# Two transformer blocks in one kernel: the fourth weight granule's low part between the two sums of squares, and the second sum inside that granule

### What is the reference?

```
def rmsnorm(x, g):
    return x * rsqrt(mean(x * x, axis=-1) + eps) * g

for l in range(2):                                # first block
    x = x + 0.5 * rmsnorm(swiglu(rmsnorm(x, g1), gate, up, down), g2)
    x = x + rmsnorm(token_mixing(rmsnorm(x, g3), w_in, ..., w_out), g4)
    x = x + 0.5 * rmsnorm(swiglu(rmsnorm(x, g5), gate, up, down), g6)
for l in range(2):                                # second block, x with 16 meta tokens ahead
    h = mixer_sublayer(h, ..., w_in, ..., w_out)
    z = causal_depthwise_conv(rms_norm(h, g) @ w_up, conv_w)    # three taps
    h = h + rms_norm((silu(z[:, :FF]) * z[:, FF:]) @ w_down, g7)
```

### Which lines change?

In the second block the sum of squares is written beside the tiles of the first two pairs of banks (`spare`), as two matmuls of half the columns, where it took a bank of its own. So the third granule is whole before the fourth in F2, and no tile waits for the logarithm. `pe_first` issues the first sum after the third granule; the second sum is issued in the middle of the fourth granule, in all stages. VectorE makes the fourth granule's low part between its two sums of x in all stages; before, it came after both (F1, F2), or GpSimd made it (M1, M2). In M1 the first step of attention takes eight tiles where it took six.

```diff
         for i in range(4):
-            steps[4 * p + i].tiles = tiles[6 * i:6 * i + 6]
+            n = ([0, 8, 14, 19, 24] if p == 0 else [0, 6, 12, 18, 24])[i:i + 2]
+            steps[4 * p + i].tiles = tiles[n[0]:n[1]]
...
+        def spare(g, h):
+
+            w = IN[g][h][1]
+            return ps[:, 2 * h:2 * h + 2, w:w + w // 2]
...
-            pe.matmul(ps[:, sum_bank(g, f"pre {h}"), 0:w], ones[:, 0:P], y[:, 0, c0:c0 + w],
-                      start=True, stop=True).then_inc(e.norm_sums, 1)
+            if KIND[g][1] == "1":
+                pe.matmul(ps[:, sum_bank(g, f"pre {h}"), 0:w], ones[:, 0:P], y[:, 0, c0:c0 + w],
+                          start=True, stop=True).then_inc(e.norm_sums, 1)
+                return
+            for i in range(2):
+                ins = pe.matmul(spare(g, h)[:, i, :], ones[:, 0:P], y[:, 0, c0 + i * (w // 2):c0 + (i + 1) * (w // 2)],
+                                start=True, stop=True)
+            ins.then_inc(e.norm_sums, 1)
...
-                if h == 1:
-                    pe_pre_sum(pe, g, 0)
                 for t in tiles[2][half:]:
                     ins = tile(h, 2, t)
-                if h == 1:
-                    pe_pre_sum(pe, g, 1)
-            for h in range(2):
-                if rest:
-                    pe.wait_ge(e.norm_log, pre(g, h))
-                for t in rest:
-                    ins = tile(h, 2, t)
             ins.then_inc(b.s.granules_done, 1)
+            pe_pre_sum(pe, g, 0)
...
             if nxt is not None:
-                for h in range(2):
-                    dve_x_sum(dve, g + 1, h, ch)
+                dve_x_sum(dve, g + 1, 0, ch)
+                fourth_lo(dve, g + 1)
+                dve_x_sum(dve, g + 1, 1, ch)
...
             for o in range(2):
+                if o == 1 and between is not None:
+                    between()
...
-            if b.conv:
-                tiles[2], rest = tiles[2][0::2], tiles[2][1::2]
-            pe_first(pe, b, g, f.gb(l), tiles, rest)
-            pe_up_granule(pe, b, l, f, 0, 3)
+            pe_first(pe, b, g, f.gb(l), tiles)
+            pe_up_granule(pe, b, l, f, 0, 3, lambda: pe_pre_sum(pe, g, 1))
...
                 if st.sc == 0:
-                    for part in st.parts:
-                        fill(part)
+                    fill(st.tiles[:4])
+                    pe_pre_sum(pe, sub, 1)
+                    fill(st.tiles[4:])
...
-            for g in range(3, 26):
-                split_lo(pool, b1, mgb(l) + g, g % 2, handover=(g == 3))
+            for g in range(4, 26):
+                split_lo(pool, b1, mgb(l) + g, g % 2, handover=(g == 4))
...
-            for h, (t0, w) in enumerate(halves(b)):
-                pe.wait_ge(e.norm_log, pre(sub, h))
...
+            for g in range(3, 8):
                 for t in range(8):
+                    if g == 3 and t == 4:
+                        pe_pre_sum(pe, sub, 1)
                     gtile(g, t)
```

More of the change, by code:

```diff
@@ L169, in schedule1 @@
     for st in steps:
-        st.parts = [st.tiles[0:2], st.tiles[2:4], st.tiles[4:6]]
+        st.parts = [st.tiles[0:2], st.tiles[2:4], st.tiles[4:]]
         st.done_in = [[g for g, t in part if t == 7] for part in st.parts]
@@ L638, in sum_bank @@
             n = {"post 1": 0, "pre 0": 1, "pre 1": 2}[what]
-            return {"F1": (1, 3, 1), "M1": (6, 4, 6), "M2": (6, 6, 7), "F2": (6, 6, 7), None: (4, 4, 4)}[
+            return {"F1": (1, 3, 1), "M1": (6, 4, 6), "M2": (1,), "F2": (1,), None: (4,)}[
                 KIND[g] if g < NSTAGES else None][n]
+        def spare(g, h):
+            w = IN[g][h][1]
+            return ps[:, 2 * h:2 * h + 2, w:w + w // 2]
         def ycols(g, h):
@@ L672, in pe_pre_sum, with pe_first @@
                 pe.wait_ge(e.norm_log, post(g - 1, 1))
-            pe.matmul(ps[:, sum_bank(g, f"pre {h}"), 0:w], ones[:, 0:P], y[:, 0, c0:c0 + w],
-                      start=True, stop=True).then_inc(e.norm_sums, 1)
-        def pe_first(pe, b, g, gb, tiles, rest=()):
+            if KIND[g][1] == "1":
[6 more added lines that the diff above has]
+            ins.then_inc(e.norm_sums, 1)
+        def pe_first(pe, b, g, gb, tiles):
             def view(bank, h, apart=False):
@@ L719, in pe_first @@
                     tile(h, 2, t)
-                if h == 1:
-                    pe_pre_sum(pe, g, 0)
                 for t in tiles[2][half:]:
                     ins = tile(h, 2, t)
-                if h == 1:
-                    pe_pre_sum(pe, g, 1)
-            for h in range(2):
-                if rest:
-                    pe.wait_ge(e.norm_log, pre(g, h))
-                for t in rest:
-                    ins = tile(h, 2, t)
             ins.then_inc(b.s.granules_done, 1)
+            pe_pre_sum(pe, g, 0)
         def act_norm(act, idx, bank, dst):
-            w = dst.shape[1]
             act.wait_ge(e.norm_sums, idx)
-            act.activation(dst, ps[:, bank, 0:w], ACT.Ln, bias=eps[:, :], scale=1.0 / D).then_inc(e.norm_log, 1)
+            src, log = (ps[:, bank, 0:dst.shape[1]], dst) if isinstance(bank, int) else (
+                bank, dst.rearrange("p (a t) -> p a t", a=2))
+            act.activation(log, src, ACT.Ln, bias=eps[:, :], scale=1.0 / D).then_inc(e.norm_log, 1)
             act.wait_ge(e.norm_log, idx)
@@ L747, in act_pre_norm @@
             t0, w = IN[g][h]
-            act_norm(act, pre(g, h), sum_bank(g, f"pre {h}"), r[:, t0:t0 + w])
+            act_norm(act, pre(g, h), sum_bank(g, f"pre {h}") if KIND[g][1] == "1" else spare(g, h), r[:, t0:t0 + w])
         def act_x_hi(act, g, col, h, p):
@@ L917, in sp_ffn, with pe_up_granule @@
                     load_raw(sp, b, f.gb(l) + UP_GRAN + 6 * m + q, q % 2, src, (k, PAIR))
-        def pe_up_granule(pe, b, l, f, i, q):
+        def pe_up_granule(pe, b, l, f, i, q, between=None):
             g = f.gb(l) + 4 * i + q
@@ L1008, in pe_ffn @@
                       for kk in range(4) for o in range(2)] for q in range(3)]
-            rest = []
-            if b.conv:
-                tiles[2], rest = tiles[2][0::2], tiles[2][1::2]
-            pe_first(pe, b, g, f.gb(l), tiles, rest)
-            pe_up_granule(pe, b, l, f, 0, 3)
+            pe_first(pe, b, g, f.gb(l), tiles)
+            pe_up_granule(pe, b, l, f, 0, 3, lambda: pe_pre_sum(pe, g, 1))
             with pe.Fori(1, UP_ITERS) as i:
@@ L1161, in first_lo, with fourth_lo @@
             split_lo(dve, b, GB[KIND_AT[g]](LAYER[g]) + j, j % 2, hi=whi[j], lo=wlo[j])
+        def fourth_lo(dve, g):
+            b = b1 if KIND[g][1] == "1" else b2
+            split_lo(dve, b, GB[KIND_AT[g]](LAYER[g]) + 3, 1, handover=(g == 0))
         def dve_ffn(dve, b, g, f, ch):
@@ L1167, in lo_split @@
             def lo_split(i, q):
-                split_lo(dve, b, gb + 4 * i + q, q % 2, handover=(g == 0 and isinstance(i, int) and q == 3))
+                split_lo(dve, b, gb + 4 * i + q, q % 2)
             def conv(i, up):
@@ L1228, in up @@
                                       ALU.subtract).then_inc(b.s.hidden_lo, 1)
-            lo_split(0, 3)
             dve.wait_ge(e.norm_made, pre(g, 1))
@@ L1944, in pe_mix2 @@
             pe_first(pe, b, sub, g2b(l), [[(gbank(g), t * P, t, t == 0, t == 7) for t in range(8)] for g in range(3)])
-            pe.wait_ge(s.weights_split, g2b(l) + 3 + 1 + CR)
-            for h, (t0, w) in enumerate(halves(b)):
-                pe.wait_ge(e.norm_log, pre(sub, h))
+            for g in range(3, 8):
                 for t in range(8):
[L1949 to L1953, removed]
+                    if g == 3 and t == 4:
+                        pe_pre_sum(pe, sub, 1)
                     gtile(g, t)
@@ L2359, in pool_mix2 @@
         def pool_mix2(pool, l):
-            for g in range(3, SPLIT2_DVE):
-                split_lo(pool, b2, g2b(l) + g, g % 2, n_of(g), handover=(g == 3))
+            for g in range(4, SPLIT2_DVE):
+                split_lo(pool, b2, g2b(l) + g, g % 2, n_of(g), handover=(g == 4))
         KIND_AT = ["f1", "m1", "f2"] * LAYERS + ["m2", "f"] * LAYERS
@@ L2478, in dve_setup @@
                             ps[:, 3, 0:PCOL[5] + PSIZE[5] - PSIZE[0]]).then_inc(s_pc, 1)
-            for h in range(2):
-                dve_x_sum(dve, 0, h, ch)
+            dve_x_sum(dve, 0, 0, ch)
+            fourth_lo(dve, 0)
+            dve_x_sum(dve, 0, 1, ch)
             dve.wait_ge(s_ld[3], 16)
```

### Where does the old version spend its time?

The page is one execution under the profiler, slowest core; times in us unless marked ns, Lnnn a source line. Parts: engine busy times, 40 slices in busy tenths (PEclk is TensorE's granted clock), DMA queues, the critical chain, the costliest instruction groups (busy, mean ns, idle before and its releaser), DMA issues.

```text
span 3470.2 us, 52759 instructions
## 1 busy us (share of the span) xinstructions
PE 3369.2 (97%) x21254; PEld 2937.3 (85%) x21254; DVE 1756.2 (51%) x2382; ACT 1414.8 (41%) x2394; POOL 311.8 (9%) x167
## 2 busy tenths in 40 slices
PE   8999999899999999999899999999999999999998
PEld 7887876788888888876788889879999988799998
DVE  5442556554425442556544426745665267366643
ACT  4322445432224322445433224465443344654432
POOL 0000122100000000122100002210000022100000
PEclk9999999999999999999999999999999999999999
DMA  4343321223332332311233332212222321122322
GB/s 116 96 120 102 101 61 55 61 85 96 88 101 87 95 97 88 107 55 55 61 89 92 94 100 68 55 47 73 91 91 90 101 60 53 53 72 88 95 87 86
DMA packets 330447, 287.45 MB, mean 83 GB/s; under 512 B 9666, under 2 KB 326170, under 8 KB 330294
## 3 DMA queue, kind: packets, MB, share of 16 engines
q1 hardware_dynamic: 329348, 283.90, 27.4%
q10 hardware_dynamic: 945, 1.37, 0.1%
HBM read 283.10 MB, written 5.27 MB: 83 GB/s over the span
## 4 chain that ended last, share of the span: by engine, by line
PE 86%; DVE 8%; ACT 4%; DMA 1%; issue 1%; SPq 0%; ACTq 0%; DVEq 0%
PE ps L605 22%; PE ps L606 21%; PE ps L607 21%; PE ps L651 3%; PE ps L652 3%; PE ps L653 3%; PE ps L1806 1%; PE ps L1808 1%; PE ps L1807 1%; DVE m_aconv L2249 1%; DVE y L780 1%; PE ps L1395 1%; PE ps L1419 1%; PE ps L1434 1%; DVE x L864 1%
## 5 line engine op out<-in xcount | busy, mean ns | idle before, releaser
L605 PE MATMUL ps<-xhi,whi 128*128 128x512 f32 (+2 forms) x3056 | 1057.0, 346 | 7.5 <-DVE m_aconv L2200 7.2
L606 PE MATMUL ps<-xlo,whi 128*128 128x512 f32 (+2 forms) x3056 | 1048.8, 343 | 0.0
L607 PE MATMUL ps<-xhi,wlo 128*128 128x512 f32 (+2 forms) x3056 | 1044.8, 342 | 0.0
L597 DVE TENSOR_TENSOR wlo<-raw,whi 128x1024 fp32r<-128x1024 f32 (+1 forms) x402 | 485.2, 1207 | 1099.4 <-ACT whi L590 1096.8
L590 ACT ACTIVATE whi<-raw 128x1024 fp32r<-128x1024 f32 (+1 forms) x493 | 513.2, 1041 | 1151.0 <-PE ps L607 1041.2
L605 PEld LDWEIGHTS ps<-xhi,whi 128*128 128x128 f32 x3056 | 578.4, 189 | 93.3 <-issue 17.3
L607 PEld LDWEIGHTS ps<-xhi,wlo 128*128 128x128 f32 x3056 | 577.2, 189 | 69.5
L606 PEld LDWEIGHTS ps<-xlo,whi 128*128 128x128 f32 x3056 | 577.9, 189 | 66.0 <-issue 0.5
L605 PE MATMUL ps<-hhi,whi 128*128 128x512 f32 (+2 forms) x1056 | 359.0, 340 | 1.9 <-issue 1.9
L606 PE MATMUL ps<-hlo,whi 128*128 128x512 f32 (+2 forms) x1056 | 358.0, 339 | 0.0
L607 PE MATMUL ps<-hhi,wlo 128*128 128x512 f32 (+2 forms) x1056 | 357.7, 339 | 0.0
(11 more groups left out here) (282 smaller groups left out, 5202.1 us busy)
## 6 DMA issues: line engine op xcount, KB each, us to landing
raw<-in_ffn_w_up_dram SPq DMA_DIRECT2D x176, 512.0 KB, 3.7
raw<-in_ffn_w_down_dram SPq DMA_DIRECT2D x120, 512.0 KB, 3.4
raw<-in_w_in_dram SPq DMA_DIRECT2D x94, 512.0 KB, 3.8
raw<-in_ffn_w_gate_dram SPq DMA_DIRECT2D x88, 512.0 KB, 3.7
raw<-in_w_out_dram SPq DMA_DIRECT2D x32, 512.0 KB, 3.4
raw<-in_ffn_w_down_dram SPq DMA_DIRECT2D x24, 256.0 KB, 2.7
tbias_scratch<-rev_scratch SPq DMA_DIRECT2D x1, 3072.0 KB
y<-tbias_scratch SPq DMA_DIRECT2D x6, 512.0 KB, 5.6
```

The source lines that it names most:

```text
L597: eng.tensor_tensor(lo[:, 0:n], raw[slot][:, 0:n], hi[:, 0:n].bitcast(F32), ALU.subtract).then_inc(b.s.weights_split, 1)
L605: pe.matmul(o, wh, hi[:, t0:t0 + w], start=first, stop=False)
L606: pe.matmul(o, wh, lo[:, t0:t0 + w], start=False, stop=False)
L607: ins = pe.matmul(o, wl, hi[:, t0:t0 + w], start=False, stop=last)
```

### How fast was the old version?

| what | value |
|---|---|
| time, median of 3 | 3469.97 us |
| profiled execution: its time, its span | 3471.96 us, 3470.2 us |
| TensorE (PE) busy | 3369.2 us, 97% |
| VectorE (DVE) busy | 1756.2 us, 51% |
| ScalarE (ACT) busy | 1414.8 us, 41% |
| GpSimd (POOL) busy | 311.8 us, 9% |
| mean granted TensorE clock | 0.991 |

### Faster or slower?

Slower: a run takes 0.77% more time than it did.

The changed kernel takes 3496.14 us, the median of 4 runs (3494.54 to 3498.51), against 3469.3 us for the kernel before (3467.99 to 3471.78, 4 runs, one more than in the table): a ratio of 1.0077 with a 95% interval of 1.006 to 1.0095. It is 26.8 us slower. The profiled execution has a span of 3494.8 us, 24.6 us more than before.

The account below looks back on a forecast made before the run. The prediction took TensorE (97% busy) to bound the kernel, so only its waits count. New waits of 28.8 us, less 9.4 and about 1, were put at +19 to 20 us: 3490 us, range 3479 to 3497.

Parts of the forecast that it names:

- What the change gains: At the ten stage starts, 9.4 us of TensorE waits go; the fourth granule's earlier low part gives under 0.5 us a stage.
- The chain's length and its cover: FFNs, second sum to fifth granule: 6.2 and 9.0 us, only 3.3 covered; new waits 2.9 us in four, 5.7 in two.
- The second block's mixers: TensorE already waits 3.6 us for a column evacuation there; the sum moves by 2.9 us, twice.
- The first block's mixers: Slack and new wait were expected to cancel a gain of 1.7 us.
- The sum: Whole kernel: 4 x 2.9 + 2 x 5.7 + 2 x 2.9 = 28.8, less 9.4 and about 1: +19 to 20 us.
- The way to the other side: Chain after second sum shortens, or fifth granule's low part was late for other reasons: 3461 us; faster given 0.08.

### Why was the prediction right, and which term it lacked?

**The main cause.** The kernel became 26.8 us slower because the second sum of squares moved away from its data and towards those who need it. After that sum ScalarE and VectorE have a fixed chain (norm, gate, SiLU, high and low part of the fifth granule), 6.2 us in the first block's FFNs and 9.0 us in the second's, and after the change TensorE comes to the fifth granule about 3.4 us after the sum. It then stood still for 23.0 us in six stages. With the fifth granule's first high and low part made ahead of the norm, and the sum left where the change put it, the 23.0 us went. One wait of 4.1 us came up in the first stage, TensorE's busy time fell by 9.0 us, and the kernel took 3468.63 us, the same as before the change (ratio 0.9997).

**What the change gains: right.** The prediction said that all 9.4 us of waits for the sums would go, and some 1 us of waits for the fourth granule. After the change there is no wait for a sum in the list, nor for that granule in the first block's FFNs, 1.2 us before. But the prediction read the 9.4 us as waits at each of the ten stage starts. They were eight waits in six stages, the four mixers and the second block's two FFNs; the first block's FFNs had none.

**The chain's length and its cover: right.** It was read off two stages of the trace before: 6.2 us with a slack of 0.5, and 9.0 us with a slack of 0.2, against a cover that shrinks to 3.3 us. After the change the chains took 6.35 and 8.99 us. The forecast of 4 x 2.9 + 2 x 5.7 = 23.0 us of new waits was measured as 23.0 us. The small slack before the change gave it away. An engine that is just in time stands in no list of waits, so the end of the chain has to be compared with the engine's arrival in the timeline.

**The second block's mixers: right.** Forecast were 2.9 us more in each of two; their wait for evacuated columns went from 7.2 to 13.1 us, that is 2.95 each. With the second sum moved up to the fourth granule's start it was 7.3 us. From the second sum to the matmul that waited it was 10.16 us before the change and 10.05 after it, so the chain kept its length here too and its cover shrank.

**The first block's mixers: half right, of little weight.** Slack and a new wait were to cancel a gain of 1.7 us. The new wait, for GpSimd's low part of the next granule, is 0.8 us in each of the two mixers, so half of each gain remained. The sum of the prediction subtracted the whole gain all the same.

**The sum.** Its terms are 28.8 us of new waits, less 9.4 and about 1, which is 18.4; the prediction wrote 19 to 20. TensorE's idle time grew by 18.0 us. The waits named above account for 20.0 of it (23.0, 5.9 and 1.7 more, 9.4 and 1.2 less); small waits elsewhere got 2 us shorter.

**The term that was missing: the clock.** The time grew by 26.8 us and not by 20, as TensorE's busy time grew by 6.6 us too. Behind five of the six new waits for the fifth granule, all but the one of 2.94 us at 1093 us, the clock was granted at 0.50, 1.2 GHz, for some microseconds. That the longer busy time comes with these waits, and not with the divided sums or the larger number of matmuls, is shown by two kernels with the same 21270 matmuls. With the fifth granule made ahead, which removed the six waits, TensorE was busy 3366.8 us. With the second sum at the fourth granule's start, which left three of them with 6.3 us in all, it was busy 3367.7 us. The changed kernel has 3375.8 us. So the measured time lay at the upper end of the range, 3496.14 in 3479 to 3497, with the direction right. No term of the sum stood for the clock; it was the width of the range that covered it.

**The way to the other side did not come about.** It was that TensorE is held at the fifth granule for other reasons, and then 3461 us. With the fifth granule taken out of the chain no wait for its low part was left in any of the six stages, so it was the chain that held TensorE there. Even that kernel takes 3468.63 us and not 3461, as the second mixers still wait 13.1 us and the first stage 4.1 us.

**VectorE's part of the change** had no term of its own. The new order is worth 11.5 us once the second sum stands inside the fourth granule: with VectorE summing both halves first, and the low part after them, the kernel took 3507.66 us. It also has a price: the low part, 1.2 us, delays the second sum's data. When the second sum was put at the fourth granule's start, TensorE waited 15.5 us for it, more than the 9.4 us of before.

What stays open: how much is to be had with the second-block mixers' chain shortened as well, where a scan of 3.39 us on VectorE stands ahead of the evacuation that TensorE waits for. No kernel here changed it.

### What carries over to other kernels?

A small operation that makes a busy engine wait can be pushed back behind other work, but all that hangs on it is pushed back too. Before moving it, measure from it to the point where the same engine meets the outcome again, and compare that chain with the work that remains in between; here 9 us of chain had 9 us of work before the move and 3.5 after it. Here it was better to take out of the chain what never needed the result, two parts of a weight granule that only stood behind the norm in their engines' order. And count a wait of TensorE as longer than it is where rows show that the clock falls behind such waits: here removing six waits of 23.0 us took 9.0 us of busy time with them.

### What did the runs show of the hardware?

The price of a low clock depends on more than the length of the wait before it. Busy time in stretches of 2 us of the changed kernel around an F1 stage at 714 us:

```profile
714.00:716.00 2.00, 0.00 (x0) 1.00 0.00 0
716.00:718.00 2.00, 1.68 (x4) 0.56 0.24 34
718.00:720.00 2.00, 2.00 (x6) 0.58 0.95 329
```

and around the F1 stage at 1090 us:

```profile
1090.00:1092.00 2.00, 0.02 (x1) 1.00 0.00 0
1092.00:1094.00 2.00, 1.04 (x5) 1.00 0.07 15
1094.00:1096.00 2.00, 2.00 (x10) 1.00 0.89 242
```

Both waits are 2.94 us long in the timeline, in the same code. Behind the one the clock was 0.56 and 0.58 on average in the next two stretches, with 6 matmuls of 512 columns in 2 us; behind the other it stayed at 1.00, with 10. Behind the new waits of three more FFN stages, 3.1 us long at 46 us, 2.9 at 1760 and 5.6 at 2432, it fell as well:

```profile
48.00:50.00 2.00, 2.00 (x6) 0.50 0.86 262
...
1762.00:1764.00 2.00, 2.00 (x6) 0.50 0.98 327
...
2432.00:2434.00 2.00, 1.92 (x9) 0.50 0.31 75
```

What decides between the two cases is not shown by these runs.

VectorE is slowed by GpSimd in the kernel before. There the two larger adds of the second sum in a first-block mixer take 4.00 us while GpSimd makes the fourth granule's low part; the same adds of the first sum, with GpSimd idle, take 1.94. After the change, with VectorE making that part itself in 1.22 us, the adds of the second sum take 1.94 too. From the timeline before, and the timeline after:

```profile
406.92 1.94 DVE L780 TENSOR_TENSOR y<-y 128x1024 f32<-128x1024 f32 x2
...
409.23 4.00 DVE L780 TENSOR_TENSOR y<-y 128x1024 f32<-128x1024 f32 x2
...
410.05 2.63 POOL L597 TENSOR_TENSOR wlo<-raw,whi 128x1024 fp32r<-128x1024 f32 x1 [44.36 <-ACT whi L590]
```

```profile
413.80 1.22 DVE L598 TENSOR_TENSOR wlo<-raw,whi 128x1024 fp32r<-128x1024 f32 x1 [0.62 <-ACT whi L591]
414.94 1.94 DVE L785 TENSOR_TENSOR y<-y 128x1024 f32<-128x1024 f32 x2
```

Over the four mixers that is 4 x 2.06 = 8.2 us less, against four more low parts of some 1.2 us each. VectorE's busy time fell by 7.4 us, from 1756.2 to 1748.8, so this accounts for a good 3 us of the fall; what made up the rest is not shown. The Trainium skill, "GPSIMD Engine Reference", section "Specifications", says that GpSimd's SBUF interfaces are shared with VectorE, with contention for VectorE instructions of two SBUF inputs; both adds here have two, and the rows agree.
